# Norms over features: the per-token factor made with tokens on partitions, then spread by products with the identity

**Profiler page.** The page is one execution under the profiler, slowest core; times in us unless marked ns, Lnnn a source line. Parts: engine busy times, 40 slices in busy tenths (PEclk is TensorE's granted clock), DMA queues, the critical chain, the costliest instruction groups (busy, mean ns, idle before and its releaser), DMA issues.

```text
span 3406.4 us, 50180 instructions
## 1 busy us (share of the span) xinstructions
PE 3224.1 (95%) x20684; PEld 2692.3 (79%) x20684; DVE 1687.3 (50%) x2364; ACT 1194.0 (35%) x1803; POOL 62.6 (2%) x27
## 2 busy tenths in 40 slices
PE   6999989998999989999999999999889999997998
PEld 4777856653888878887666999998779999886898
DVE  2223348674332343333355556653756656358465
ACT  4222243462322242223235434432244443232443
POOL 0000012000000000000000000000100000001000
PEclk8999989999999999999999999999899999998999
DMA  6544312472222222222211554543124545330353
GB/s 279 199 153 168 137 61 74 154 292 74 90 96 99 99 74 99 99 94 88 94 70 38 191 182 163 184 148 124 39 87 181 183 166 178 127 119 2 136 186 112
DMA packets 60727, 437.99 MB, mean 129 GB/s; under 512 B 6752, under 2 KB 8032, under 8 KB 8160
## 3 DMA queue, kind: packets, MB, share of 16 engines
q1 hardware_dynamic: 59216, 424.70, 34.2%
q0 software_dynamic: 576, 7.26, 0.5%
q10 hardware_dynamic: 720, 2.91, 0.2%
HBM read 433.78 MB, written 1.05 MB: 128 GB/s over the span
## 4 chain that ended last, share of the span: by engine, by line
PE 84%; DVE 8%; ACT 4%; DMA 2%; issue 1%; DVEq 0%; SPq 0%; ACTq 0%
PE bankA L546 29%; PE bankV L546 28%; PE bankA L479 13%; PE bankV L479 4%; PE bankA L385 2%; DMA ring<-in_stream 2%; DVE arena L933 1%; PE bankA L1072 1%; PE bankV L1035 1%; ACT arena L333 1%; PE bankV L1779 1%; PE bankA L1061 1%; ACT w_hi L410 1%; ACT h_hi L340 1%; DVE arena L937 1%
## 5 line engine op out<-in xcount | busy, mean ns | idle before, releaser
L416 DVE TENSOR_TENSOR w_lo<-ring,w_hi 128x2048 fp32r<-128x2048 f32 x264 | 605.1, 2292 | 866.5 <-ACT w_hi L410 865.6
L410 ACT ACTIVATE w_hi<-ring 128x2048 fp32r<-128x2048 f32 x264 | 504.1, 1909 | 649.5 <-PE bankA L546 528.9
L546 PE MATMUL bankA<-h_hi,w_lo 128*128 128x256 f32 (+2 forms) x1408 | 463.4, 329 | 45.7 <-DVE h_lo L458 30.8
L546 PE MATMUL bankV<-h_hi,w_lo 128*128 128x256 f32 (+2 forms) x1408 | 456.5, 324 | 4.9 <-DVE w_lo L416 4.9
L546 PE MATMUL bankA<-h_lo,w_hi 128*128 128x256 f32 (+2 forms) x1408 | 459.2, 326 | 0.0
L546 PE MATMUL bankA<-h_hi,w_hi 128*128 128x256 f32 (+2 forms) x1408 | 458.9, 326 | 0.0
L546 PE MATMUL bankV<-h_hi,w_hi 128*128 128x256 f32 (+2 forms) x1408 | 454.3, 323 | 0.0
L546 PE MATMUL bankV<-h_lo,w_hi 128*128 128x256 f32 (+2 forms) x1408 | 454.3, 323 | 0.0
L546 PEld LDWEIGHTS bankA<-h_hi,w_lo 128*128 128x128 f32 (+1 forms) x1408 | 270.2, 192 | 78.4 <-issue 37.2
L479 PE MATMUL bankA<-hT,ring 128*128 128x256 f32 (+2 forms) x1168 | 304.1, 421 | 13.2 <-ACT hT L333 6.7
L479 PEld LDWEIGHTS bankA<-hT,ring 128*128 128x128 f32 (+1 forms) x1168 | 223.8, 193 | 89.8 <-issue 55.4
(11 more groups left out here) (288 smaller groups left out, 4343.2 us busy)
## 6 DMA issues: line engine op xcount, KB each, us to landing
ring<-in_stream SPq DMA_DIRECT2D x404, 1024.0 KB, 4.8
shared<-in_tab POOLq DMA_DIRECT2D x1, 2144.0 KB, 11.2
xT<-in_xT ACTq DMA_DIRECT2D x1, 2048.0 KB, 16.8
arena<-in_bias POOLq DMA_DIRECT2D x1, 2048.0 KB, 8.7
pk<-in_pack POOLq DMA_DIRECT2D x1, 1613.0 KB, 11.1
shared<-in_tab POOLq DMA_DIRECT2D x1, 1280.0 KB, 14.3
out<-hT SPq DMA_DIRECT2D x1, 1024.0 KB, 4.5
const<-in_const ACTq DMA_DIRECT2D x1, 513.0 KB, 5.4
```

The costliest lines, as they stand in the source:

```text
L410: act.eng.activation(w_hi[:, sp % 2, :], ring[:, c % WEIGHT_SLOTS, :], ACT.Copy).then_inc(hi_made, 1)
L416: v.eng.tensor_tensor(w_lo[:, sp % 2, :], ring[:, c % WEIGHT_SLOTS, :], w_hi[:, sp % 2, :].bitcast(F32), ALU.subtract).then_inc(used[c % W ...
L546: ins = pe.eng.matmul(out, l[wc], r, start=start and q == 0, stop=stop and q == 2)
```

**Timings so far.**

| | before |
|---|---|
| median of 3 runs | 3409.1 us |
| profiled execution, its time | 3408.24 us |
| its span | 3406.4 us |
| PE (matmul) busy | 3224.1 us, 95% |
| DVE busy | 1687.3 us, 50% |
| ACT busy | 1194.0 us, 35% |
| chain that ended last, by engine | PE 84%, DVE 8%, ACT 4%, DMA 2% |
| reciprocals of the nine norms | x5 of 128x512 at 3353 ns, x4 of 128x256 at 1752 ns |
| granted TensorE clock, mean of the span | 0.972 |
| granted clock from 22 to 24 us | 0.50 |
| granted clock from 38 to 40 us | 1.00 |

**Reference program.**

```python
def rms_norm(x, gain=None):
    xf = x.astype(jnp.float32)
    y = xf * lax.rsqrt(jnp.mean(xf * xf, axis=-1, keepdims=True) + EPS)
    if gain is not None:
        y = y * gain.astype(jnp.float32)
    return y.astype(x.dtype)

def modulate(h, shift, scale):
    return h * (1.0 + scale) + shift

# first stack, each layer (the same for the context)
x = x + 0.5 * mx[2] * swiglu(modulate(rms_norm(x), mx[0], mx[1]), *ffn1)
h = modulate(rms_norm(x), mx[3], mx[4])
...
x = x + mx[5] * y
x = x + 0.5 * mx[8] * swiglu(modulate(rms_norm(x), mx[6], mx[7]), *ffn2)
# second stack
h = rmsnorm(x, mix_norm[l])
...
return rmsnorm(x, final_norm)
```

**Modification.** The sums are made the other way round: for each group of 128 tokens the squares are the stationary operand and one column of ones moves, so that the sums stand with one token per partition, one column per group (4 for 512 tokens, 2 for 256). Root and reciprocal work on these columns. Then TensorE multiplies each column, broadcast along its row as the stationary operand, by the identity, which spreads the factor to all partitions of a second PSUM bank; VectorE's scaling reads it there. The last scaling frees that bank, so its signal to the next reader is given by an instruction of its own.

```diff
--- before.py
+++ after.py
@@ -241,6 +241,7 @@
         mod_turn = sem("modulation_turn")
         x_made, h_made = sem("x_tiles_made"), sem("h_tile_made")
         side_read = sem("side_modulation_read")
+        rsum_made = sem("norm_factor_made")
         head_summed = sem("index_head_summed")
         split_used, hi_made = sem("split_used"), sem("leading_part_made")
         gate_scaled, gate_made = sem("gate_tile_scaled"), sem("gate_tile_activated")
@@ -298,7 +299,16 @@
             for k in range(KD):
                 if k % 2 == 0:
                     pe.wait_ge(a_pe, pe.next(a_pe))
-                ins = stream.mm(pe, bank[:, 0:n], ones[128], squares[:, k, 0:n], k == 0, k == KD - 1)
+                for q in range(n // P):
+                    ins = stream.mm(pe, bank[:, q:q + 1], squares[:, k, q * P:(q + 1) * P], ones[128][:, 0:1],
+                                    k + q == 0, k == KD - 1 and q == n // P - 1)
+            ins.then_inc(full["V"][j % 4], 1)
+            j = pe.take("V")
+            pe.wait_ge(freed["V"][j % 4], pe.opens(j))
+            pe.wait_ge(rsum_made, pe.next(rsum_made))
+            for q in range(n // P):
+                ins = pe.eng.matmul(banks["V"][j % 4][:, q * P:(q + 1) * P], bass.broadcast_tensor_aps(rsum[:, q:q + 1], ones[128])[0],
+                                    cat["ident"], start=True, stop=True)
             ins.then_inc(full["V"][j % 4], 1)
 
         FFN = {"h_lo": h_lo, "ahead": 0}
@@ -321,7 +331,8 @@
             for k in range(0, KD, 2):
                 act.wait_ge(x_made, act.next(x_made))
                 act.eng.activation(squares[:, k:k + 2, 0:n], xT[:, k:k + 2, 0:n], ACT.Square).then_inc(a_pe, 1)
-            act_root(act, act.take("V"), rsum[:, 0:n], D, par("eps"))
+            act_root(act, act.take("V"), rsum[:, 0:n // P], D, par("eps"))
+            act.job["V"] += 1
 
         def act_spread(act, n, affine, split):
 
@@ -428,29 +439,36 @@
             if split in (FFN, FFN_SIDE):
                 v.seen[hi_made] = v.job["split"]
                 vec_lo(v, split["ahead"], 0)
-            vec_rsum(v, n)
-            vec_spread(v, n, affine, gain, split)
+            vec_spread(v, n, vec_rsum(v, n), affine, gain, split)
 
         def vec_rsum(v, n):
 
             j = v.take("V")
             v.wait_ge(freed["V"][j % 4], v.frees(j))
-            v.eng.reciprocal(rsum[:, 0:n], rsum[:, 0:n]).then_inc(v_self, 1)
-            v.wait_ge(v_self, v.next(v_self))
-
-        def vec_spread(v, n, affine, gain, split):
-
+            v.eng.reciprocal(rsum[:, 0:n // P], rsum[:, 0:n // P]).then_inc(rsum_made, 1)
+            return v.take("V")
+
+        def vec_spread(v, n, spread, affine, gain, split):
+
+            v.wait_ge(full["V"][spread % 4], v.fills(spread))
+            factor = banks["V"][spread % 4][:, 0:n]
             for k in range(KD + 2 * bool(split)):
                 if k < KD:
                     out = silb[:, k % 4, 0:n] if split else hT[:, k, 0:n]
                     if affine:
-                        ins = v.eng.tensor_tensor(out, xT[:, k, 0:n], rsum[:, 0:n], ALU.mult)
+                        ins = v.eng.tensor_tensor(out, xT[:, k, 0:n], factor, ALU.mult)
                     else:
-                        ins = v.eng.scalar_tensor_tensor(out, xT[:, k, 0:n], par(gain, k), rsum[:, 0:n], ALU.mult, ALU.mult)
-                    if affine or split:
+                        ins = v.eng.scalar_tensor_tensor(out, xT[:, k, 0:n], par(gain, k), factor, ALU.mult, ALU.mult)
+                    if k == KD - 1:
+                        ins.then_inc(freed["V"][spread % 4], 1)
+                        v.wait_ge(freed["V"][spread % 4], v.frees(spread))
+                    elif affine or split:
                         ins.then_inc(v_self, 1)
                         v.wait_ge(v_self, v.next(v_self))
+                    if affine or split:
                         v.eng.sem_inc(v_a, 1)
+                    elif gain != "final" and k == KD - 1:
+                        v.eng.sem_inc(h_made, 1)
                     elif gain != "final":
                         ins.then_inc(h_made, 1)
                 if split and k >= 2:
@@ -458,7 +476,7 @@
                     v.eng.tensor_tensor(split["h_lo"][:, k - 2, 0:n], silb[:, (k - 2) % 4, 0:n], h_hi[:, k - 2, 0:n].bitcast(F32),
                                         ALU.subtract).then_inc(h_made, 1)
             if gain == "final":
-                ins.then_inc(s_vdone, 1)
+                v.eng.sem_inc(s_vdone, 1)
 
 
         class Stream:
@@ -2381,13 +2399,13 @@
             v.stage()
             jm = v.take("V")
             v.stage()
-            vec_rsum(v, TC)
+            spread = vec_rsum(v, TC)
             v.stage()
             vec_mod(v, jm)
             v.stage()
             v.seen[hi_made] = v.job["split"]
             vec_lo(v, FFN_SIDE["ahead"], 0)
-            vec_spread(v, TC, 1, None, FFN_SIDE)
+            vec_spread(v, TC, spread, 1, None, FFN_SIDE)
             vec_ffn(v, TC, F1, 2, True)
             eng.wait_ge(s_tab, 32)
             j = v.job["A"] - 5
```

**After the run.** Run time stayed within half a per cent, up by 0.44%.

The changed kernel took 3426.4 us in the median of eight runs (3410.3 to 3430.8), the kernel before 3408.7 (3404.5 to 3412.4): 1.0044 times as long by the ratio, with a 95% interval of 1.0028 to 1.0061. That is 0.44% slower, some 15 us (the two medians lie 17.7 us apart), where 10 us less had been forecast. The profiled execution was the shortest of the eight, 3410.3 us, so its trace shows the cheap end of what happens.

What follows compares the result with a forecast made beforehand. TensorE (95% busy) was taken to bound the kernel, with serial norm links on its chain of waits; 1.6 us saved per 512-token norm and 1.0 per 256-token norm, four each, about 10 us, gave 3399 us, range 3389 to 3409.

Steps and rivals of the forecast that it cites:

- The first norm counts for nothing, since other work follows while it waits: First of nine norms, at 26 us: other work follows while it waits, so no gain or loss was counted.
- The sums run at full clock: 7.8 us for 512 tokens, 3.9 for 256: Sums with one moving column: 32 products 7.8 us against 6.88, 16 products 3.9 against 3.66; 0.9 and 0.25 us more.
- the price of a product: One-column product in the sums: 0.244 us each, from eight such products in 1.95 us at full clock.
- Root and reciprocal fall to 0.2 us each: Per norm: reciprocal from 3.37 (1.76) us, root from 0.69 (0.48), to about 0.2; saves 3.65 (1.85) for 512 (256) tokens.
- The products with the identity add 1.0 and 0.5 us: Four (two) spreading products per norm of 512 (256) tokens: about 1.0 (0.5) us plus 0.1 us handover, same path.
- Reading the factor from PSUM costs nothing: VectorE's scaling after each norm: reading the factor from PSUM was expected to cost about nothing.
- 1.6 and 1.0 us less for each later norm: Net gain per norm of 512 and 256 tokens, four of each: about 10 us in all.
- VectorE's first scaling behind the first mixing stage is stretched to 3.7 us beside GpSimd, which may swallow part of one norm's gain: First norm after a mixing stage: scaling stretched to 3.7 us beside a GpSimd subtraction may swallow part of one gain.
- Half clock in the sums is the strongest way to the other side, 3420 us: Sums at half clock: up to 7 us more per 512-token norm; in half of them, about 3420 us; slower: 0.09.
- the sixteen records of 3.58 us at half clock: Row cited for the half-clock risk: the same sixteen records that took 1.95 us at full clock took 3.58 us.

**Why the prediction was wrong.**

The main cause of the measured slowdown: with one moving column, TensorE does little but load weights, and the chip grants it half clock (1.2 in place of 2.4 GHz) in the middle of the sums, or never raises it. At full clock the records of these sums start 0.112 us apart, at half clock 0.213. In all sixteen later norms of 512 tokens that were traced with one column moving (three traces of the changed kernel, one with the first norm put back) the clock fell during the sums, 2.4 to 5.6 us after their start; in the eight of the kernel before and of the variant with 128 columns it never did. Letting 128 columns of ones stream through the same products, with the same weight loads, kept the clock at full through the later sums and turned a kernel 0.3 to 0.4% slower than the one before into one 0.67% faster (medians 3390.8 and 3412.9 us, ratio 0.9933, 0.9916 to 0.9951). The Trainium skill, in "TensorE: Matmul & The Clock Gate", section "What's actually happening", says that the throttled state is the default and that activity releases it. These traces agree in that the clock rose in the first norm's sums with 128 columns moving (1.00 from 31.5 to 35.5 us) and was still 0.50 at 39 us with one. They add that weight loads one behind another, with PE and PEld busy all the time, did not hold the clock up: 3.2 us of such records at 1.00 were followed, without a gap, by 6.0 us at 0.50.

Step by step:

- *The first norm counts for nothing, since other work follows while it waits.* This step failed, and it is the largest miss. That other work stands behind the norm in TensorE's in-order list. Before, TensorE went on to it after the sums; now it must first wait for root and reciprocal and do the spreading. With this norm alone made the new way the kernel took 3417.9 us against 3407.0 (1.0034, 1.0019 to 1.0049), as much as most of the loss. With this norm alone put back it took 1.0012 times the kernel before (0.9990 to 1.0034), where the whole change stood at 1.0028 beside it, 4 to 5 us more, so how much of the loss is the first norm's is not settled closer than between 4 and 12 us. The first norm's sums ran at half clock from end to end, the modulation products behind it freed their weight slots late, and the first feed-forward block started 9.3 us late, at 53.6 in place of 44.3 us. With 128 columns moving that delay was 3.1 us, so about 6.2 us of the 9.3 are the clock's and 3.1 the wait in line with what follows from it.
- *The sums run at full clock: 7.8 us for 512 tokens, 3.9 for 256.* Failed as a term: 10.0, 9.0 and 8.6 us were on the chain in three of the norms of 512 tokens, up to 11.4 in a later trace. When the clock stays at full, 7.16 us is what they take, so the price of a product was if anything too high and the clock under it was wrong. For 256 tokens the sums are nearly over when the clock falls (3.7 to 4.2 us, up to 4.8 in the variants), and there the term about held.
- *Root and reciprocal fall to 0.2 us each.* About right: 0.27 and 0.19 us.
- *The products with the identity add 1.0 and 0.5 us.* They took 2.06 and 1.21 us, again at half clock; with the clock kept up, 1.14 and 0.70.
- *Reading the factor from PSUM costs nothing.* Right: the scaling of 512 columns into `hT` took 688 ns with the factor in PSUM and 692 with it in SBUF.
- *1.6 and 1.0 us less for each later norm.* Failed with the terms above. From first sum to first scaling the norm near 470 us lost 1.7 us, that near 845 lost 0.9 by the timeline, that near 1220 lost 0.7 (11.01 to 11.72), that near 1600 lost 0.3 (11.01 to 11.30), and the short ones lay between a gain of 0.45 and a loss of 0.1. With the clock kept up the gain was 2.05 us for 512 tokens and 0.85 for 256 (5.98 to 5.13): the sum would have stood.
- *VectorE's first scaling behind the first mixing stage is stretched to 3.7 us beside GpSimd, which may swallow part of one norm's gain.* It went the other way. With the factor in PSUM that scaling took 0.69 us beside the same GpSimd subtraction, and the stretch moved to VectorE's subtraction behind it, 2.02 us. From the first sum to the first product of the next block this norm took 17.6 us before and after, so its 1.7 us were won back there.
- *Half clock in the sums is the strongest way to the other side, 3420 us.* This was the right mechanism with nearly the right time and far too small a chance. That the time came near is in part luck: it was reckoned from up to 7 us more in half of the later norms' sums, where the sums came out 1 to 4 us above the 7.8 expected, and a large part of the loss came from the first norm, which the reckoning left out. The row for it was at hand: the sixteen records of 3.58 us at half clock, and the other sixteen of 1.95 us came right behind a stretch of products of 256 columns. They were at full clock when they began and only 1.95 us long, so they said nothing about 7 us of such products.

There was a second loss that the prediction did not price: the clock stays low into the next block. In the 35 us from the first sum of each of the eight later norms the trace's record of the granted clock has 74 us at half before the change, 106 after it, and 46 with 128 columns moving. The last figure fits that variant's gain of more than the 8.5 us which the norms' own links give (four times 2.05 and four times 0.85, less 3.1): by 2299 us its trace had won 15.6 us since the first norm, where the links of six norms give 9.9. At the end the trace is only 10.2 us ahead, with 7 and 10 us more at half clock than the kernel before in the two mixing stages of the second stack; it is that of the longest of the four executions, and what the others gained beyond it, up to the 22 us between the medians, was not traced.

Two things stay open. In the first trace of the changed kernel the delay of 9.3 us at the start shrinks to 2 us by the end, mostly between 2360 and 3020 us, where all the code but one short norm is the same. Half of that is one stretch of the second stack's mixing, at which the kernel before was at half clock and the changed one was not (first row before, second row after, some 6 us later for the same work):

```profile
3010.50:3017.00 6.50, 6.50 (x16) 4.76 (x15) 2.81 (x7) 3.65 (x6) 0.00 (x0) 0.50 0.00 0
3016.00:3023.00 7.00, 7.00 (x32) 5.90 (x33) 4.61 (x11) 3.98 (x7) 0.00 (x0) 1.00 0.28 88
```

There the delay fell by 3.3 us. So single traces differ by where the clock happens to fall in unchanged code as well, and a few microseconds between two traces say little of the norms; why it falls there in one execution and not in the next is not shown. Nor does the total at half clock alone order different kernels: with only the first norm changed 203 us of it go with a span of 3413.5 us, in the first trace of the changed kernel 222 us with 3408.5. The kernel before varies by up to 14 us from run to run itself (3403.6 to 3417.6 in one set). And the longest executions, up to 3440 us, were not traced. Their mean granted clock is lower (0.956 at 3440 us, 0.966 at 3412), which fits the clock as their cause too, but in which stages it fell was not seen.

**What to carry to other kernels.**

Count TensorE's time in products with few moving columns at half clock unless a stretch of just that kind and length is seen at full clock; PE busy in the profile is no sign that the clock is held. If the sum over one column is wanted and the weight load sets the pace anyway, try streaming 128 columns: here it cost no time (records 0.112 us apart at full clock with 1 column and with 128) and kept the clock up. And before calling a stage free because other work follows it, look at which queue that work stands in: a new round trip to two other engines in an in-order list delays all behind it, here as far as the weight transfers.

**What the runs showed of the hardware that was not expected.**

- The same 64 records of sums took from 8.6 to 11.4 us, depending on where in them the clock was cut. The spread of the whole kernel is wider with it: the changed kernel's runs lie within 20 and 28 us in the two sets, those of the kernel before within 8 and 14. With the first norm alone put back the spread was still 30 us in ten runs, and with the first norm alone changed 4.5 us in five, which points at the later norms.
- VectorE's first scaling after the first mixing stage's norm was stretched to 3.72 us beside GpSimd's subtraction (472.4 to 477.0 us). With the factor read from PSUM the scaling took 0.69 us beside the same subtraction, and VectorE's subtraction behind it, with two operands in SBUF, was stretched in its place, to 2.02 us in the changed kernel and 2.97 in the variant with 128 columns. Timeline of the latter, 474 to 482 us:

```profile
474.62 0.69 DVE L459 TENSOR_TENSOR arena<-xT,bankV 128x512 f32<-128x512 f32 x1 [1.31 <-PE bankV L310]
475.05 4.56 POOL L372 TENSOR_TENSOR mix_w_lo<-ring,w_hi 128x2048 fp32r<-128x2048 f32 x1 [430.42 <-ACT w_hi L360]
...
477.20 2.97 DVE L476 TENSOR_TENSOR mix_h_lo<-arena,h_hi 128x512 fp32r<-128x512 f32 x1 [0.20 <-ACT h_hi L351]
```

  The Trainium skill, "SBUF — State Buffer", section "SBUF: two separate sides", says of the pair of ports that VectorE and GpSimd share that a VectorE operation with two SBUF inputs competes for it with a GpSimd operation that reads SBUF, and that one of them blocks the other altogether. The trace agrees, with 0.69 us for one SBUF input and 2.97 for two: the VectorE operation that was caught began in the midst of the GpSimd one and ended 0.6 us behind it (480.2 and 479.6 us), about the 0.69 us that it takes by itself.
